# Attention: two output projection pieces multiplied inside the attention loop, four split there

**Profile.** The page is one execution under the profiler, slowest core; times in us unless marked ns, Lnnn a source line. Parts: engine busy times, 40 slices in busy tenths (PEclk is TensorE's granted clock), DMA queues, the critical chain, the costliest instruction groups (busy, mean ns, idle before and its releaser), DMA issues.

```text
span 1854.9 us, 25617 instructions
## 1 busy us (share of the span) xinstructions
PE 1795.8 (97%) x10135; PEld 1316.4 (71%) x10136; DVE 1131.6 (61%) x1486; ACT 917.7 (49%) x1436; POOL 54.6 (3%) x49
## 2 busy tenths in 40 slices
PE   6989999999999999899999999999999999999997
PEld 5976788888888877687888576665666666655564
DVE  3266466766657797687867565565555555545553
ACT  3235482222246636587756455444454444444433
POOL 1000000000000121101200000000000000000000
PEclk9999999999999999999999999999999999999999
DMA  9457215565455532032259999999999999999996
GB/s 355 148 197 259 91 46 182 194 205 193 157 182 189 162 112 66 26 92 69 92 192 354 387 391 407 409 412 415 410 406 412 412 413 409 409 412 412 413 407 249
DMA packets 182601, 498.21 MB, mean 269 GB/s; under 512 B 10363, under 2 KB 62923, under 8 KB 168139
## 3 DMA queue, kind: packets, MB, share of 16 engines
q1 hardware_dynamic: 181904, 495.93, 70.8%
q10 hardware_dynamic: 571, 0.57, 0.1%
HBM read 495.42 MB, written 1.05 MB: 268 GB/s over the span
## 4 chain that ended last, share of the span: by engine, by line
PE 76%; DVE 8%; DMA 5%; ACT 5%; SPq 3%; issue 2%; ACTq 0%; POOL 0%; DVEq 0%; POOLq 0%
PE bank L978 12%; PE bank L979 11%; PE bank L980 11%; PE bank L1668 9%; PE bank L1660 4%; PE bank L1243 4%; PE bank L1245 4%; PE bank L1244 4%; DMA raw<-in_moe_gu_w_dram 3%; SPq L859 2%; DVE ar L3032 2%; PE bank L1343 1%; PE bank L1344 1%; PE bank L1345 1%; PE bank L1009 1%
## 5 line engine op out<-in xcount | busy, mean ns | idle before, releaser
L2672 DVE TENSOR_TENSOR lo<-raw,hi 128x1024 fp32r<-128x1024 f32 x182 | 217.1, 1222 | 170.2 <-ACT hi L1962 168.1
L2653 DVE TENSOR_TENSOR lo<-raw,hi 128x1024 fp32r<-128x1024 f32 x172 | 212.9, 1243 | 146.0 <-ACT hi L1942 144.7
L1942 ACT ACTIVATE hi<-raw 128x1024 fp32r<-128x1024 f32 x156 | 164.5, 1059 | 260.0 <-PE bank L1245 172.7
L1962 ACT ACTIVATE hi<-raw 128x1024 fp32r<-128x1024 f32 x182 | 187.0, 1057 | 145.2 <-PE bank L980 52.6
L978 PE MATMUL bank<-hi,xg_t 128*128 128x512 f32 x448 | 182.4, 407 | 3.3 <-DVE xg_t L3222 1.2
L979 PE MATMUL bank<-lo,xg_t 128*128 128x512 f32 x448 | 175.2, 391 | 0.0
L980 PE MATMUL bank<-hi,xg_t 128*128 128x512 f32 x448 | 174.9, 390 | 0.0
L2672 DVE TENSOR_TENSOR lo<-ar,hi 128x1024 fp32r<-128x1024 f32 x94 | 112.1, 1222 | 90.5 <-ACT hi L1962 89.3
L978 PE MATMUL bank<-hi,hth 128*128 128x512 f32 x400 | 160.0, 400 | 1.9 <-DVE lo L2672 1.9
L979 PE MATMUL bank<-lo,hth 128*128 128x512 f32 x400 | 156.0, 390 | 0.0
L980 PE MATMUL bank<-hi,htl 128*128 128x512 f32 x400 | 155.8, 389 | 0.0
(11 more groups left out here) (404 smaller groups left out, 3287.6 us busy)
## 6 DMA issues: line engine op xcount, KB each, us to landing
raw<-in_moe_gu_w_dram SPq DMA_DIRECT2D x126, 1024.0 KB, 15.8
raw<-in_moe_down_w_dram SPq DMA_DIRECT2D x60, 1024.0 KB, 16.0
ar<-in_moe_gu_w_dram SPq DMA_DIRECT2D x59, 1024.0 KB, 17.9
out_slot<-in_moe_gu_w_dram SPq DMA_DIRECT2D x39, 1024.0 KB, 15.7
ar<-in_moe_down_w_dram SPq DMA_DIRECT2D x33, 1024.0 KB, 15.7
raw<-in_ada_w_dram SPq DMA_DIRECT2D x14, 2048.0 KB, 9.2
raw<-in_ffn_gu_w_dram SPq DMA_DIRECT2D x22, 1024.0 KB, 5.2
raw<-in_ffn_down_w_dram SPq DMA_DIRECT2D x22, 1024.0 KB, 4.9
```

The lines of the kernel that those rows point to most:

```text
L1942: A_(hi[:, p % SPL, :], raw[:, slot(u), (p % 2) * PIECE:(p % 2 + 1) * PIECE], ACT.Copy).then_inc(hi_ready, 1)
L1962: A_(hi[:, q % SPL, :], m_raw(i)[:, (q % 2) * PIECE:(q % 2 + 1) * PIECE], ACT.Copy).then_inc(m_hi, 1)
L2653: TT(lo[:, p % SPL, :], raw[:, u, h * PIECE:(h + 1) * PIECE], hi[:, p % SPL, :].bitcast(F32), ALU.subtract).then_inc(done, 1)
L2672: TT(lo[:, q % SPL, :], src[:, (q % 2) * PIECE:(q % 2 + 1) * PIECE], hi[:, q % SPL, :].bitcast(F32), ALU.subtract).then_inc(m_lo, 1)
```

**Starting point.**

| What | Before |
|---|---|
| time, median of 3 runs | 1855.97 us (1855.74 to 1855.99) |
| the profiled execution's own time | 1856.86 us |
| its span | 1854.9 us |
| PE, PEld, DVE, ACT, POOL busy | 97%, 71%, 61%, 49%, 3% |
| TensorE's granted clock, 166 to 174, 174 to 182, 182 to 190, 190 to 198, 198 to 206 us | 1.00, 0.96, 0.83, 0.81, 0.98 |
| first matmul of the output projection | 205.09 us |
| first transpose of the norm after it | 249.91 us |
| first matmul of the feed-forward part | 263.4 us |

**Computes.**

```python
px = hx @ w_in
q_x = _rope(_rms_norm(q_x, q_norm_w), cos, sin)        # 8 heads of 64, 2 key/value heads
k_all = jnp.concatenate([k_c, k_x], axis=1)
a_x = _blocked_attention(q_x, k_all, v_all)            # latent queries: 512 keys
y_x = jnp.concatenate([_fourier_mix(u_x), a_x], axis=-1) @ w_out
a_c = _attend(q_c, k_c, v_c)                           # context queries: 256 keys
y_c = jnp.concatenate([_fourier_mix(u_c), a_c], axis=-1) @ w_out
x = x + mx[2] * _rms_norm(yx, norm_w[i, 1])
hx = _modulate(_rms_norm(x, norm_w[i, 2]), mx[3], mx[4])
```

**Change tried.** The first four pieces of the output projection are split inside the loop, one each at the end of rounds 9 to 12, and a fifth in the last round. Pieces 0 and 1 are multiplied in rounds 20 and 21, where matmuls without a use (`fill`) stood; the fill of six after the loop is gone too. The gate rows move from behind pieces 1 and 5 to behind pieces 5 and 8. The accumulators are placed in other banks, and the waits that the end of the loop had stand at the pieces that need them.

```diff
         def grow_bank(r, k):
-            return bank[4 + 2 * (r % 2) + k]
+            return bank[(4 + 2 * (r % 2) if r >= 4 else 2 + 2 * (r % 2)) + k]
+        def mixout_bank(ps, half, b2):
+            return bank[(6, 0 if ps == 0 else 4)[half] + b2]
...
+        MIXOUT_READY = {9: 1, 10: 2, 11: 3, 12: 4, N_PAIRS + 1: 5}
... TensorE
+            def mix_out_part(i, b2):
+                ps, r = divmod(i, N_MIXOUT // 2)
+                half, q = divmod(r, 4)
+                p = P_MIXOUT + i
+                if b2 == 0:
+                    pe.wait_ge(lo_ready, p + 1)
+                    if i == 0:
+                        pe.wait_ge(dft_lo, 8)
+                        pe.wait_ge(ada_done, N_RAW_ADA)
+                    if i == 2:
+                        pe.wait_ge(at_ol, 2)
+                    if i == 4:
+                        pe.wait_ge(at_exp, 32)
+                    if i == 8:
+                        pe.wait_ge(at_ol, 4)
+                        pe.wait_ge(lin_evac, LIN_MIXOUT + 2)
+                    if i == 12:
+                        pe.wait_ge(grow_ready, 4)
+                a = (2 * ps + b2) * P
+                for t in range(2):
+                    k = 2 * q + t
+                    m = tok3(mixout_bank(ps, half, b2)[:, :], xh[:, k, a:a + P], xl[:, k, a:a + P],
+                             *wpart(p, t, 512), first=(k == 0), last=(k == KC - 1))
+                if b2 == 1:
+                    m.then_inc(piece_used, 1)
             for j in range(N_PAIRS + 2):
...
-                if j >= CTX_PAIR:
-                    fill(bank[7][:, 256:512], 1 if j % 4 else 2 if j < N_PAIRS else 3)
+                if CTX_PAIR <= j < N_PAIRS:
+                    fill(bank[7][:, 256:512], 1 if j % 4 else 2)
                 if ("att" in [k for k, _ in pair_of(j - 2)]):
                     att_pv([i for _, i in pair_of(j - 2)])
+                if j >= N_PAIRS:
+                    for b2 in range(2):
+                        mix_out_part(j - N_PAIRS, b2)
                 for k, i in pair_of(j - 1):
                     (dft_2 if k == "dft" else att_t)(i)
...
-            fill(bank[7][:, 256:512], 6)
-            pe.wait_ge(at_ol, 4)
-            pe.wait_ge(dft_lo, 8)
-            pe.wait_ge(ada_done, N_RAW_ADA)
...
-            for i in range(N_MIXOUT):
-                mix_out(i)
-                if i == 1:
+            for i in range(2, N_MIXOUT):
+                for b2 in range(2):
+                    mix_out_part(i, b2)
+                if i == 5:
                     pe.wait_ge(mod_ready, 5)
+                    pe.wait_ge(at_ol, 4)
                     grow_(0)
                     grow_(1)
-                if i == 5:
+                if i == 8:
                     pe.wait_ge(grow_ready, 2)
                     grow_(2)
                     grow_(3)
... ScalarE, end of a round of the loop
+                if j in MIXOUT_READY:
+                    hi_to(P_MIXOUT + MIXOUT_READY[j])
                 for k, i in pair_of(j - 2):
                     stage_3(k, i)
-            hi_to(2 * S_MIXOUT + SPL)
... ScalarE, after the loop
-            for i in range(N_MIXOUT):
+            for i in range(2, N_MIXOUT):
                 hi_to(P_MIXOUT + i + 1 + SPL)
-                if i == 2:
+                if i == 5:
+                    mix_evac(0, 0)
+                if i == 6:
                     grow_out(0)
-                if i == 3:
                     grow_out(1)
-                    mix_evac(0, 0)
-                if i in (5, 6):
-                    grow_out(i - 3)
+                if i in (9, 10):
+                    grow_out(i - 7)
... VectorE, end of a round of the loop
                 for k, i in pair_of(j - 2):
                     stage_3(k, i)
-            lo_to(2 * S_MIXOUT + SPL)
+                if j in MIXOUT_READY:
+                    lo_to(P_MIXOUT + MIXOUT_READY[j])
...
-            for i in range(N_MIXOUT):
+            for i in range(2, N_MIXOUT):
                 lo_to(P_MIXOUT + i + 1 + SPL)
```

More of the change, by code:

```diff
@@ L1194, in grow_ @@
                 m.then_inc(grow_t, 1)
[L1196 to L1203, removed]
-                for b2 in range(2):
[L1205 to L1210, removed]
-            for i in range(N_MIXOUT):
-                mix_out(i)
-                if i == 1:
+            for i in range(2, N_MIXOUT):
+                for b2 in range(2):
+                    mix_out_part(i, b2)
+                if i == 5:
                     pe.wait_ge(mod_ready, 5)
+                    pe.wait_ge(at_ol, 4)
                     grow_(0)
                     grow_(1)
-                if i == 5:
+                if i == 8:
                     pe.wait_ge(grow_ready, 2)
@@ L2123, in mix_evac @@
                 for b2 in range(2):
-                    A_(y[:, 2 * ps + b2, half * 512:(half + 1) * 512], bank[4 * ps + 2 * b2 + half][:, :], ACT.Copy
+                    A_(y[:, 2 * ps + b2, half * 512:(half + 1) * 512], mixout_bank(ps, half, b2)[:, :], ACT.Copy
                        ).then_inc(lin_evac, 1)
-            for i in range(N_MIXOUT):
+            for i in range(2, N_MIXOUT):
                 hi_to(P_MIXOUT + i + 1 + SPL)
-                if i == 2:
+                if i == 5:
+                    mix_evac(0, 0)
+                if i == 6:
                     grow_out(0)
-                if i == 3:
                     grow_out(1)
-                    mix_evac(0, 0)
-                if i in (5, 6):
-                    grow_out(i - 3)
+                if i in (9, 10):
+                    grow_out(i - 7)
                 if i == 7:
```

**Outcome.** About level: a run takes 0.25% more time than it did.

| What | Before | After |
|---|---|---|
| time, median | 1855.86 us (8 runs, 1854.37 to 1857.43) | 1860.72 us (8 runs, 1859.42 to 1866.17) |
| ratio to before, 95% interval | | 1.0025 (1.0016 to 1.0034) |
| profiled execution's time and span | 1856.86 and 1854.9 us | 1859.66 and 1857.7 us |
| round 9's first exponential | 158.38 us | 156.72 us |
| round 13's first exponential, after it | 16.5 us | 27.7 us |

The change costs 4.9 us by the medians. The two profiled executions already stand 1.66 us apart at round 9, where no instruction has changed yet, so the stretches are counted from that round's first exponential (row minus row, of the timelines of ScalarE and TensorE).

What follows compares the result with a forecast made beforehand. VectorE was taken to bound the latent attention rounds, TensorE the stretch after the loop until the next norm. A cost of about 13 us against a gain of about 5.3 gave net +7.7: 1863.5 us, 8 in 10 between 1857.5 and 1868.5.

Steps and rivals of the forecast that it cites:

- Cost of the splits, about 13 us: Rounds 9 to 12: early splits' rounding copies on ScalarE and subtractions on VectorE cost 2.3 + 12.0 - 1.4, about 13 us.
- 2.3 us for copy and subtraction: Round 9: ScalarE has time before the attention output, so the early split costs only about 2.3 us.
- three times 4.0: Rounds 10, 11 and 12: VectorE's queue stands until ScalarE's late copy, then subtracts; about 4.0 us more in each.
- 1.4 of wait: Round 13: VectorE's existing wait of 1.42 us for TensorE absorbs that much of the splits' cost.
- VectorE's queue in order: Ends of the early-split rounds: VectorE's queue stands until ScalarE has made the rounding copy; its subtraction takes 1.24 us.
- A lower clock could add a little: VectorE's stalls leave TensorE idler, and a lower granted clock could add a little time; no size given.
- Pieces in the loop and no wait behind it, 3.3 us: Loop's end: TensorE's first-split wait, about 2.9 us, goes; pieces 0 and 1 end near 207.5 instead of 210.82, 3.3 us.
- 2 us of idle before the norm's transposes: After the loop: transposes at 249.91 wait for TensorE's own queue, which gains about 2 us of idle.
- where 7 were forecast: After the loop: gate-row matmuls of 3.57 us move behind piece 8, so the post norm starts some 7 us sooner.
- 5.3 forecast: TensorE's queue up to the norm's transposes: 3.3 us and about 2 us of idle gained, about 5.3 us in all.
- The other side, only VectorE's work paid: Rival: ScalarE's copies run ahead, only VectorE's 1.24 x 4 paid, half hidden; about 1853 us; faster 0.12, within 0.2% 0.15.

**Why the prediction was right.**

It forecast a slower kernel, 1863.5 us with a range of 1857.5 to 1868.5; 1860.72 was measured. The main cause is the one it named: in three of the four rounds with an early split VectorE stands until ScalarE has written the rounded copy, and then ScalarE waits for VectorE; in the first of them the copy and the subtraction only add their own time. With the four splits added alone to the kernel before, the time rose by 9.6 us; with them taken out of the changed kernel it fell by 8.1; with only VectorE's half moved one round later, so that the copy was ready, by 5.1.

- *Cost of the splits, about 13 us.* Measured 11.2 us from round 9's first exponential to round 13's. The order of the work was as forecast, the first round with its 2.3 us for copy and subtraction included; the sizes per round were 2.1, 3.6, 3.5 and 2.0 us instead of 2.3 and three times 4.0 less 1.4 of wait (intervals between the first exponentials of rounds 9 to 13: 6.7, 3.1, 3.0, 3.7 before; 8.8, 6.8, 6.5, 5.7 after). With VectorE's subtractions one round later, all four are done by round 14, and there 7.9 us of a loss of 10.8 were gone: most of the price was the wait, and about 3 us the work (3.0 by the medians, 1855.61 against 1852.61 without the splits).
- *VectorE's queue in order.* The Trainium skill, page "PSUM — Partial Sum Buffer", section "Engine vs sequencer instructions", says that the queues of ScalarE and VectorE are strict first in, first out. The trace agrees: VectorE stood 2.69, 2.76 and 2.55 us before the subtractions, with the next normalisation behind them in its queue; in the first of these rounds ScalarE had delivered that one's input by 166.24, while VectorE stood from 166.29 to 168.98.
- *A lower clock could add a little.* This step had the wrong sign. The low stretch came earlier, at a granted clock of 0.57 and 0.50. In rounds 9 to 13, which VectorE set, it cost nothing: with filler matmuls that held the clock at 1.00 they took 27.74 us instead of 27.73; round 14 took 2.66 us instead of 2.22. The later rounds then ran at 0.99 to 1.00 where the kernel before had 0.81 to 0.83, and the loss shrank from 10.8 us at round 14 to 9.6 at round 19. With the splits alone in the kernel before, where 190 to 198 us had 0.79, it stayed at 10.8 and 10.9. The step from 11.2 at round 13 to 10.8 at round 14 isn't the clock's: it is there with the splits alone too.
- *Pieces in the loop and no wait behind it, 3.3 us.* Measured about 6 us in the changed kernel: the loss was 10.1 us at the last product with the values and 3.9 at the feed-forward part. The parts are the 3.0 us from that product's end (202.07) to the first piece (205.09), which had been filler, and the 2.9 us of one piece (12 matmuls in the trace, not 24) that no longer follows the last product. The 3.3 us are the term that was mis-sized. Against it stands piece 0, ahead of the last transposes: from round 19's first exponential to the last product's start it was 6.0 us before, 7.9 with the change but without its early splits (part of both at a clock of 0.50), and 6.5 in the changed kernel, at 1.00. So the piece cost 2.0 us at a like clock and 0.6 net of the higher one.
- *2 us of idle before the norm's transposes.* This step failed. TensorE was idle there for only 0.23 us; four filler matmuls (eight records) took 1.89, and they stand in the changed kernel too:

```profile
247.79 1.89 PE L985 MATMUL bank<-con 128*128 128x256 f32 x8
249.91 1.09 PE L1040 MATMUL bank<-con,ar 128*128 128x128 f32 x8 [0.23 <-DVE ar L2721]
```

(The timeline of TensorE in the kernel before.) What the step built on did hold: counted from the last product with the values, the post norm's first row on ScalarE came 25.9 us later instead of 35.0, 9 us sooner where 7 were forecast, and the transposes then waited for TensorE's own queue, their input ready at 249.66 and TensorE at the fillers until 252.19. The two errors of the gain nearly cancelled, 5.3 forecast and 6.2 measured, which is luck. So the sum missed mainly by the 1.8 us of the rounds and the 1.7 us of loss that went again between rounds 13 and 19, 1.2 of them by the clock. Net at the feed-forward part: 3.9 us in the profiled executions, 4.9 by the medians of the whole kernel; the 1 us between them is within the spread of the runs.

- *The other side, only VectorE's work paid.* It was the right rival: the kernel with the subtraction one round later is that case. It put the unhidden work at half of 5 us, and about 3 were measured; at 1855.61 us, not 1853, that kernel was level with the kernel before. In the change as made ScalarE can't run ahead, since its copy comes behind the round's exponentials and copies.

**What to carry to other kernels.**

Work that fills an idle engine in a pipelined loop is cheap only if nothing in its queue has to stand for another engine's work of the same round; give the second half of a pair its place one round later. Before an insertion is priced by its duration, look at how much later its input comes than its place in the queue: here about 2.7 us of wait were paid for 1.2 us of work. Idle time ahead of an instruction must be read from the instruction before it: what looks like slack can be a filler that stays.

**What the runs showed of the hardware.**

TensorE was granted half its clock (0.50, the 1.2 GHz level of two) in some stretches behind a wait, and 1.00 (2.4 GHz) again later: in the changed kernel it was idle from 162 to 164 us and had 0.50 from 168 to 172, where it was busy throughout, and 1.00 from 174 to 176. Not every such wait was followed by it: with the subtractions one round later TensorE was busy for 0.56 of the 2 us from 178 to 180, and the clock stayed at 1.00 up to 206. Of the Trainium skill, the page "TensorE: Matmul & The Clock Gate", section "What's actually happening", names these two levels and an idle and a busy state; the trace agrees with 0.50 and 1.00 in stretches of 2 us. What wasn't expected is that where the low stretch falls decides what it costs: nothing in rounds 9 to 13 of the changed kernel, which VectorE set (27.73 us, 27.74 at 1.00), but about 1.5 us in rounds 14 to 19, where VectorE waited for TensorE too (1.89 us in round 16 before the change). Those rounds took 14.4 us in the two kernels that had 1.00 there throughout and 15.8 to 15.9 in three that had not. A dip to 0.50 ahead of the changed code, between 112 and 118 us, was in the profiled executions of three kernels and not in those of three others, and those three reached round 9 1.4 to 1.7 us sooner; why it was there in some is open, and a single profile is no finer than that.
